# Loading the down weights of a mixture of experts from ScalarE's DMA queue

## What was changed

SyncE now loads only gate/up weights for experts 1 to 31. The down weights of expert b are issued by ScalarE, as four transfers right behind the store of the rows of expert b - 1. That store waits until the last down matmul of expert b - 1 is done, so the four transfers have no wait of their own. The down weights of expert 0 are loaded by SyncE as before.

```diff
-            def load_down(b):
-                for k in range(8, 11):
-                    sp.wait_ge(S["d_used"], 3 * (b - 1) + k - 7)
-                    load_slice(k, b).then_inc(slice_in[k], 16)
-                sp.wait_ge(S["y_done"], b)
-                load_slice(11, b).then_inc(slice_in[11], 16)
-
-            load_gate_up(1)
-            for b in range(2, NE):
+            for b in range(1, NE):
                 load_gate_up(b)
-                load_down(b - 1)
-            load_down(NE - 1)
...
+            def load_down(b):
+
+                for k in range(8, 12):
+                    src = d["w_down"][0, b, (k - 8) * 2 * P:(k - 7) * 2 * P, :].rearrange("(c p) n -> p c n", p=P)
+                    dst = ring[:, k * SLOT:(k + 1) * SLOT].rearrange("p (c n) -> p c n", c=2)
+                    act_e.dma_start(dst, src).then_inc(slice_in[k], 16)
+
...
                 store_y(b - 1)
+                load_down(b)
```

## The computation

```python
def expert_block(args):
    tok, e = args
    xb = x2[tok]
    gu = xb @ w_gate_up[e] + b_gate_up[e]
    gt = jnp.minimum(gu[:, :D_FF], SWIGLU_LIMIT)
    up = jnp.clip(gu[:, D_FF:], -SWIGLU_LIMIT, SWIGLU_LIMIT)
    glu = gt * jax.nn.sigmoid(gt * SWIGLU_ALPHA)
    return ((up + 1.0) * glu) @ w_down[e] + b_down[e]
```

## Baseline

| what | before |
|---|---|
| median of 3 runs | 1457.32 us (1455.18 to 1463.18) |
| the profiled execution: its time | 1464.59 us |
| the profiled execution: its span | 1462.7 us |
| TensorE matmuls busy | 1251.4 us (86% of the span) |
| DVE, ScalarE, GpSimd busy | 282.3, 186.8, 49.8 us |
| SyncE's DMA queue | 492.68 MB, 84.9% of 16 engines' span |
| ScalarE's DMA queue | 15.57 MB, 2.8% |
| chain that ended last: waits for gate/up transfers | 48% of the span |

### Profiler output for the unedited kernel

How to read it: one execution, slowest core, us unless ns; L and a number is a source line. 1 busy time by engine, 2 the same in 40 slices (tenths; PEclk the granted TensorE clock), 3 DMA queues, 4 the chain that set the end, 5 groups by cost and what they waited for, 6 DMA issues and landing times.

```text
span 1462.7 us, 14664 instructions
## 1 busy us (share of the span) xinstructions
PE 1251.4 (86%) x6135; PEld 510.3 (35%) x6135; DVE 282.3 (19%) x572; ACT 186.8 (13%) x385; POOL 49.8 (3%) x69
## 2 busy tenths in 40 slices
PE   7997998999968999888888888888888888888860
PEld 3455676666442332222222222222222222222210
DVE  2232442223332111000110001100001100011005
ACT  2211423212020010000000000000000000000001
POOL 0000002600000000000000000000000000000003
PEclk9997999999968999999999999999999999999995
DMA  7769468798725999999999999999999999999974
GB/s 261 282 232 403 171 232 285 223 269 278 289 115 232 398 419 418 418 416 417 419 419 419 417 416 418 419 419 417 416 418 418 418 418 416 417 418 417 419 271 161
DMA packets 122545, 516.66 MB, mean 353 GB/s; under 512 B 10112, under 2 KB 33280, under 8 KB 89056
## 3 DMA queue, kind: packets, MB, share of 16 engines
q1 hardware_dynamic: 112000, 492.68, 84.9%
q10 hardware_dynamic: 8144, 15.57, 2.8%
q0 software_dynamic: 2336, 7.47, 1.6%
HBM read 500.12 MB, written 50.07 MB: 376 GB/s over the span
## 4 chain that ended last, share of the span: by engine, by line
DMA 52%; PE 35%; SPq 6%; DVE 3%; ACT 1%; issue 1%; ACTq 1%; POOL 0%; DVEq 0%; POOLq 0%
DMA ring<-in_w_gate_up 48%; PE ps L1276 8%; PE ps L973 6%; SPq L509 5%; PE ps L948 4%; PE ps L1214 2%; PE ps L1205 2%; PE ps L1309 2%; DMA ring<-in_w_down 2%; PE ps L1087 1%; PE ps L1071 1%; PE ps L1008 1%; PE ps L1254 1%; PE ps L957 1%; PE ps L915 1%
## 5 line engine op out<-in xcount | busy, mean ns | idle before, releaser
L1276 PE MATMUL ps<-ring,cring 128*64 128x512 f32 x2048 | 485.8, 604 | 109.3 <-DMA ring<-in_w_gate_up 107.5
L1276 PEld LDWEIGHTS ps<-ring,cring 128*64 128x64 f32 x2048 | 133.1, 137 | 455.7 <-DMA ring<-in_w_gate_up 270.4
L1309 PE MATMUL ps<-ring,cring 128*64 128x512 f32 x1024 | 233.6, 598 | 1.4 <-DMA ring<-in_w_down 0.8
L1635 DVE TENSOR_TENSOR cring<-ps,params 128x512 f32<-128x512 f32 x32 | 22.1, 691 | 718.7 <-PE ps L1264 718.7
L1309 PEld LDWEIGHTS ps<-ring,cring 128*64 128x64 f32 x1024 | 69.9, 137 | 122.6 <-issue 116.1
L973 PE MATMUL ps<-hT,ring 128*128 128x288 f32 x384 | 102.2, 423 | 5.9 <-ACT ring L721 5.9
L1254 PE MATMUL ps<-h_tok,cring 128*64 128x512 f32 (+1 forms) x384 | 96.0, 618 | 3.1 <-DVE cring L1626 3.1
L861 ACT ACTIVATE cring<-ps 128x512 f32<-128x512 f32 x32 | 19.1, 597 | 526.3 <-PE ps L1292 526.3
L973 PEld LDWEIGHTS ps<-hT,ring 128*128 128x128 f32 x384 | 73.9, 197 | 32.2 <-ACT ring L721 6.4
L948 PE MATMUL ps<-ring,hT 128*128 128x512 f32 (+3 forms) x240 | 73.6, 564 | 0.5 <-DVE hT L1388 0.5
L867 ACT ACTIVATE cring<-ps 128x512 f32<-128x512 f32 x32 | 19.1, 597 | 237.4 <-PE ps L1309 237.4
(11 more groups left out here) (291 smaller groups left out, 778.4 us busy)
## 6 DMA issues: line engine op xcount, KB each, us to landing
ring<-in_w_gate_up SPq DMA_DIRECT2D x256, 1024.0 KB, 21.4
ring<-in_w_down SPq DMA_DIRECT2D x128, 1024.0 KB, 25.3
ring<-in_w_in SPq DMA_DIRECT2D x10, 2048.0 KB, 8.8
out_dil_k_s<-in_cache_dil_k SPq DMA_DIRECT2D x8, 2044.0 KB
out_dil_v_s<-in_cache_dil_v SPq DMA_DIRECT2D x8, 2044.0 KB
expert_rows<-cring ACTq DMA_DIRECT2D x64, 128.0 KB, 6.7
expert_rows<-ring ACTq DMA_DIRECT2D x1, 4608.0 KB, 21.7
cring<-in_cache_dil_k SPq DMA_DIRECT2D x8, 512.0 KB, 4.6
```

What stands on the lines that cost most here:

```text
L1276: ins = pe.matmul(bank(gu0 + u)[64 * h:64 * h + 64, :], xTe[:, k % 4, (k // 4) * 64:(k // 4) * 64 + 64], ring[:, a:a + 512], start=(k == 0 ...
L1309: ins = pe.matmul(bank(5)[64 * h:64 * h + 64, :], aTe[:, kk % 4, (kk // 4) * 64:(kk // 4) * 64 + 64], ring[:, a:a + 512], start=False, sto ...
L1635: v.tensor_tensor(xTe4, xps, gain_x, ALU.mult).then_inc(S["xt_ready"], 1)
```

## On the chip

The kernel now needs 11.2% more time.

The changed kernel takes 1622.91 us (median of 4 runs, 1620.77 to 1625.04) against 1458.72 us before: a ratio of 1.1124, with an interval of 1.1085 to 1.1162. That is 164 us slower, ten times what was forecast.

The account below looks back on a forecast made before the run. The prediction took the kernel to be bound by the DMA engines where the change acts. It summed 1457 + 7 (start) + 10 (end) = 1474 us, with a range of 1461 to 1488.

Parts of the forecast that it names:

- the engines are what bounds the loop, at 418 GB/s: Middle of the expert loop: DMA engines fully busy at 418 GB/s, an expert's twelve slices filling its period of some 30.7 us.
- the change removes no byte: Middle of the expert loop: bytes stay the same, so this part cannot get shorter by the change.
- TensorE will wait longer inside gate/up and less ahead of down, while the engines stay busy: Middle of the loop: down weights share the engines with gate/up weights through a second queue, shifting TensorE's waits.
- four more issues on ScalarE cost nothing by themselves: ScalarE: four more issues come about 16 us before their successor's result is needed, and cost nothing.
- A gap of 7 us at the start: Experts 1 and 2: gate/up transfers done by about 517, down bytes flow near 525; about 7 us of idle DMA.
- of 10 us at the end: Expert 31: its down slices wait for the down matmuls of 30, eviction and stores; the end moves by about 10 us.
- The stretch that the gap at the start was read from, up to 522.7 us: Start: nothing may start until the down matmuls, taken as those of expert 0, end at 522.7 us.
- twelve slices of 2.51 us: Middle of the loop: a 1 MB slice takes about 2.51 us; an expert's twelve fill some 30.7 us.
- from 1395.6 to 1407.6 us: End, kernel before: basis for down matmuls of 30 ending some 11 us after the last gate/up slice.
- two queues might get more out of the engines than one: Full load, 890 us: 3% more would give back 26 us, about 1448 us; little weight, chance of faster 0.09.

## Review

### Why the prediction was wrong

**What costs the time.** The main cause is the sharing of the DMA engines between the two queues by packets, together with the late release of the down slots. With both queues at work, each moved as many packets as the other in 5 us (190 and 191), but 1.41 MB of gate/up weights in rows of 8 KB against 0.72 MB of down weights in rows of 4 KB. The engines changed queues after every row, long or short: in the trace of these 5 us, wherever exactly one packet of weights starts 2 to 5 ns ahead of another's end, it is of the other queue in 229 of 233 cases. In the loop the last down slice was used 25 to 32 us after its issue; by then the gate/up slots were full or nearly so, and the engines stood empty, up to some 8 us at the end of an expert and 4.2 us in the mean (an estimate from a share of 0.90 against 1.02), until the last down matmuls, an eviction and two stores let the next transfers start. Each expert took 35.9 us in place of 30.9. With the down rows widened to 8 KB and all else as changed, the kernel took 1465.48 us, 3 us above the kernel before that ran beside it (interval -1 to 7), where the changed one took 1622.91: nearly all of the 164 us hangs on the size of the packets.

**It needs both parts.** With one queue and the late release the kernel took 1465.78 us; with two queues, uneven packets, and each of the first three down transfers of an expert again waiting for its own slot only, 1467.27 us. Only the two together gave 11%. Either the down weights must come in time, or their next transfers must be waiting when they do.

The Trainium skill, in "DMA: Bandwidth & Descriptors", section "Queues, rings and completion order", says that a DMA engine takes turns between its queues at the granularity of packets, with typically 9 to 17 descriptors in a packet. The trace agrees that the queues take turns, but not on the length of one: here it was one row, which the profile counts as a packet. If a turn were an engine's whole part of a slice, eight rows of 8 KB or sixteen of 4 KB (an estimate by that page's figure), both queues would have moved the same bytes; the measured 1.41 and 0.72 MB decide against it.

**Point by point.**

- That the engines are what bounds the loop, at 418 GB/s, and that the change removes no byte: right. The kernels that kept the engines full all took 1465 to 1493 us.
- "TensorE will wait longer inside gate/up and less ahead of down, while the engines stay busy": this is the step that failed. It put the cost of the second queue in the middle of the loop at nothing, and did not ask what share of the bytes each queue would get. The down weights got one third. So the waits for transfers went the other way, none in gate/up and 207.6 us ahead of down slices (before, 107.5 and 0.8 us), and the engines did not stay busy: their share fell from 1.02 to 0.90, and each expert took 5.0 us more.
- That four more issues on ScalarE cost nothing by themselves: right as far as the runs show. With 8 KB rows in both queues they were all there, and the ratio to before was 1.0023.
- A gap of 7 us at the start and of 10 us at the end, 17 us in all, since the down slices wait for the last down matmul, its eviction and two stores: the mechanism is there, but it was sized too large at the ends and left out in between, where it cost most. The late release on one queue cost 4 us, and on two queues with 8 KB rows in both 3 us (interval -1 to 7). In windows of 1 us of the run on one queue, the engines lacked 6.7 us of full rate near the end (1395 to 1405 us) and 1.0 us at the start (492 to 495 us). The stretch that the gap at the start was read from, up to 522.7 us, was the down part of expert 1; that of expert 0 ended at 497.2 us, so the start was read one expert too late. Three of its figures are also off by a little: twelve slices of 2.51 us are 30.1 us and not 30.7, from 517 to 525 us is 8 us and not 7, and from 1395.6 to 1407.6 us is 12 us and not 11. In the middle of the two kernels named here the engines were at their full share, so there was no third loss that would make up the difference.
- That two queues might get more out of the engines than one, as the way to no slowdown: no run shows it. Two queues with 8 KB packets moved 419 GB/s, one queue 418.

**What was suspected and fell.** TensorE's clock fell to half (granted 0.50, which is 1.2 GHz, in the stretch behind waits of 4.7 and 3.8 us for down slices), and the last slice took 3.68 us in place of 1.94. It looked like a part of the loss. With six extra matmuls, whose results are never read, in these waits the slice took 1.94 us again, and the kernel took 1658.61 us: nothing came back. So the slow clock came with the waits, and was no main cause.

### What to carry to other kernels

Before a stream of transfers goes to a second queue, compare the length of its contiguous rows with that of the other queue's rows: here bytes were shared in their ratio, and laying the slower stream out in longer rows took back nearly all the loss. A transfer that is issued only after the last use of what it replaces has to land within one round of the loop; issue it slot by slot, and the share matters little. Where one queue keeps the engines at a full share, as here, a second one had nothing to give (419 against 418 GB/s): look for a stretch in which they stand empty.

### What the runs showed of the hardware

- Two queues shared the engines row by row: in 229 of 233 cases the packet that followed was of the other queue, and the counts were 190 and 191 packets in 5 us with rows of 8 and 4 KB, 141 and 143 with 8 KB in both, and 277 and 281 with 4 KB in both.
- With 4 KB packets in both queues the engines were at a share of 1.03 and moved 410 GB/s; with 8 KB in both, 419 GB/s at 1.01. A packet of 4 KB took 160 ns in the median, and one of 8 KB 311 to 312 ns.
- Six extra matmuls in the waits kept the clock up (0.97 against 0.89 from 782 to 1028 us), and the kernel became slower, not faster: the ratio to before rose from 1.112 to 1.137. Why was not tested.
- Eighteen float32 matmuls into one half of the columns took 15.2 us, where four in alternating halves took 1.94 us.
